# Memory and decode rows moved from a stage of their own into rounds of the prior stage

**Trace summary.** The page is one execution under the profiler, slowest core; times in us unless marked ns, Lnnn a source line. Parts: engine busy times, 40 slices in busy tenths (PEclk is TensorE's granted clock), DMA queues, the critical chain, the costliest instruction groups (busy, mean ns, idle before and its releaser), DMA issues.

```text
span 3350.3 us, 50950 instructions; the slowest of 8 cores (3306.5 to 3350.3 us)
## 1 busy us (share of the span) xinstructions
PE 3101.9 (93%) x18293; PEld 1552.8 (46%) x18609; DVE 1373.0 (41%) x2110; ACT 920.5 (27%) x1509; POOL 85.5 (3%) x137
## 2 busy tenths in 40 slices
PE   3599999789999999679999998999999999999998
PEld 2355554344444455334455453544444444444443
DVE  1476675335310244355756744522222222222333
ACT  1567775012301344202122125211111111111111
POOL 0000000000000000000010100000000000000000
PEclk8799999899999999889999998999999999999999
DMA  4773334865441100299999715732221213135553
GB/s 97 214 198 131 115 119 111 204 176 159 140 110 39 26 14 26 50 161 166 168 157 166 143 39 159 175 81 44 43 53 37 57 35 61 35 60 116 190 203 120
DMA packets 166916, 368.36 MB, mean 110 GB/s; under 512 B 80147, under 2 KB 115652, under 8 KB 147012
## 3 DMA queue, kind: packets, MB, share of 16 engines
q1 hardware_dynamic: 114712, 240.28, 25.3%
q0 software_dynamic: 49648, 108.00, 19.8%
q10 hardware_dynamic: 2312, 16.81, 1.2%
HBM read 398.84 MB, written 121.63 MB: 155 GB/s over the span
## 4 chain that ended last, share of the span: by engine, by line
PE 87%; DMA 5%; issue 2%; DVE 2%; ACT 2%; another core or an unknown queue 1%; SPq 0%; DVEq 0%; ACTq 0%; POOL 0%; POOLq 0%
PE bank L2451 20%; PE bank L1653 12%; PE bank L2575 7%; PE bank L2457 7%; PE bank L1176 6%; PE bank L548 5%; PE bank L985 5%; PE bank L514 5%; PE bank L991 4%; PE bank L979 2%; PE bank L977 2%; PE bank L1618 2%; PE bank L504 1%; PE bank L527 1%; PE bank L2087 1%
## 5 line engine op out<-in xcount | busy, mean ns | idle before, releaser
L1653 PE MATMUL bank<-hTo,ringA 128*128 128x512 bf16 x1886 | 436.8, 384 | 45.8 <-DMA ringA<-w 43.9
L2485 DVE TENSOR_TENSOR mg<-bank,sg 128x512 f32<-128x512 f32 (+1 forms) x240 | 140.7, 586 | 662.8 <-PE bank L2457 640.0
L2451 PE MATMUL bank<-hTo,ringA 128*128 128x512 bf16 x1498 | 346.8, 381 | 9.1 <-issue 7.0
L2451 PE MATMUL bank<-hTo,ringB 128*128 128x512 bf16 x1496 | 343.7, 379 | 2.3
L2470 ACT ACTIVATE sg<-bank 128x512 f32<-128x512 f32 (+1 forms) x240 | 122.9, 512 | 782.4 <-PE bank L2451 781.9
L1653 PEld LDWEIGHTS bank<-hTo,ringA 128*128 128x128 bf16 x1920 | 189.5, 99 | 266.0 <-issue 54.0
L2451 PEld LDWEIGHTS bank<-hTo,ringA 128*128 128x128 bf16 x1536 | 150.3, 98 | 188.8 <-issue 11.1
L2451 PEld LDWEIGHTS bank<-hTo,ringB 128*128 128x128 bf16 x1536 | 149.7, 98 | 179.4
L514 PE MATMUL bank<-khr,hr 128*128 128x512 bf16 x722 | 172.9, 379 | 6.1 <-DVE G L675 3.1
L548 PE MATMUL bank<-ringA,hTr 128*128 128x512 bf16 x764 | 173.2, 380 | 1.0 <-DVE khr L665 0.6
L1793 DVE TENSOR_TENSOR t2s<-bank,actA 64x512 f32<-64x512 f32 x192 | 132.3, 689 | 6.0
(11 more groups left out here) (410 smaller groups left out, 4284.9 us busy)
## 6 DMA issues: line engine op xcount, KB each, us to landing
xr<-xs SPq DMA_DIRECT2D x48, 1024.0 KB, 5.8
s_s<-c SPq DMA_DIRECT2D x72, 512.0 KB, 16.2
actA<-xs SPq DMA_DIRECT2D x32, 1024.0 KB, 6.8
Zs<-stg SPq DMA_DIRECT2D x69, 256.0 KB, 3.1
ringA<-w POOLq DMA_DIRECT2D x32, 512.0 KB, 20.5
y_own<-actA ACTq DMA_DIRECT2D x16, 1024.0 KB, 4.4
ringA<-wgm POOLq DMA_DIRECT2D x8, 1536.0 KB, 11.1
ringB<-wgm POOLq DMA_DIRECT2D x8, 1536.0 KB, 11.0
```

The source lines that it names most:

```text
L1653: m_ = te.matmul(b_main[x.gi % 3][:, :], lhsT=wch[:, n % 4, c, :], rhs=hTo[:, x.tb, c, :], start=c == 0, stop=c == NCH - 1)
L2451: m_ = te.matmul(bank[n % 4][:, 0:N], lhsT=wgt[k][:, br, c, :], rhs=rhs, start=c == 0, stop=c == NCH - 1)
L2485: d = br_ok.up(ve.tensor_tensor(out=dst[:, 0:N], in0=bank[4 + n % 4][:, 0:N], in1=sg[n % 3][:, 0:N], op=ALU.mult))
```

**Timings so far.**

| | before |
|---|---|
| median of 3 runs | 3355.02 us (3353.82 to 3751.07) |
| profiled execution, its own time | 3351.64 us |
| span of its slowest core (core 4) | 3350.3 us |
| spans of the 8 cores | 3306.5 to 3350.3 us |
| mean granted TensorE clock, core by core | 0.967 to 0.973 of full speed |
| TensorE matmul busy | 3101.9 us, 93% of the span |
| VectorE / ScalarE busy | 1373.0 us, 41% / 920.5 us, 27% |
| chain that ended last | TensorE 87%, DMA 5%, VectorE 2%, ScalarE 2%, issue 2% |
| TensorE's waits up to 800 us: first prior transposes | 16.6 us, for the normalised tile |
| TensorE's waits up to 800 us: memory multiplies | 21.7 us, for their weights |

**Task.**

```python
def _rmsnorm(x, g):
    xf = x.astype(jnp.float32)
    y = xf * lax.rsqrt(jnp.mean(xf * xf, axis=-1, keepdims=True) + EPS)
    return (y * g.astype(jnp.float32)).astype(x.dtype)
...
def _mem_kv(mem, g_mem, w_mem_kv):
    kv = _rmsnorm(mem, g_mem) @ w_mem_kv
    return kv.reshape(mem.shape[0], mem.shape[1], 2, MEM_HEADS, MEM_HD)


def _layer(x, mem_kv, gla_s0, swa_bufs, pos0, g_norm, w_in, w_alpha2, b_alpha, g_gla_out,
           w_proj_a, w_proj_b, w_proj_c, w_out):
    nbat, L, _ = x.shape
    h = _rmsnorm(x, g_norm)
    z = h @ w_in
...
    log_a = jax.nn.log_sigmoid((ga @ w_alpha2 + b_alpha).astype(jnp.float32)) / GLA_TAU
    o_a, gla_s = _gla(_heads(gq, GLA_HEADS, GLA_DK), _heads(gk, GLA_HEADS, GLA_DK),
                      _heads(gv, GLA_HEADS, GLA_DV), _heads(log_a, GLA_HEADS, GLA_DK), gla_s0)
...
    pos = pos0 + jnp.arange(L, dtype=jnp.int32)
    n_sh = SWA_GROUPS * SWA_HEADS
    q_b = _rope(_heads(sq, n_sh, SWA_HD), pos)
    k_b = _rope(_heads(sk, n_sh, SWA_HD), pos)
...
    sc = jnp.einsum('blhe,bmhe->bhlm', qm, mem_kv[:, :, 0].astype(jnp.float32))
    pm = jax.nn.softmax(sc, axis=-1)
    o_c = jnp.einsum('bhlm,bmhe->blhe', pm, mem_kv[:, :, 1].astype(jnp.float32)).reshape(nbat, L, MEM_W).astype(x.dtype)
    y_c = (o_c * jax.nn.silu(mr)) @ w_proj_c
...
    x = x + (g_a * y_a + g_b * y_b + g_c * y_c) @ w_out
    return x, gla_s, new_bufs
```

**Modification.** The stage of the memory and decode rows is gone. The rows are loaded in front of prior tiles 3, 4 and 5 into the lower part of `G` (not yet in use), normalised by ScalarE at the ends of rounds 0, 1 and 2, and transposed in rounds 1, 2 and 3 through the two banks that the pieces use from round 4 on. The memory multiplies stand in rounds 6 (keys, rows), 7 (keys, columns) and 10 (values), in the same two banks. Both weight halves go through `ringB`, one after the other. The transposed memory rows and the fp32 result share `wv0` with the tables, so the 8 table chunks now start at round 12 and take 4 rounds each; `wv0` is loaded after the last of them is stored. The fence behind the constants is a wait of three engines; SyncE and GpSimd do not wait there.

```diff
--- before.py
+++ after.py
@@ -228,130 +228,10 @@
...
-        fence()
...
-        def build_hT(rows, sizes, gt, hT):
...
-            hmT = sb(st, "hmT", [128, NCH, 256], BF16)
-            mk = sb(st, "mk", [128, 2, 1024], F32)
-            wbm = [sb(st, "wbm%d" % k, [128, NCH, 512], BF16) for k in range(2)]
-            wm_ld = [sig("wmem_landed0", "sw_dma"), sig("wmem_landed1", "sw_dma")]
...
-            build_hT(mem, [128, 128], gm, hmT)
...
-            memkv_gpsimd()
-            memkv_tensor()
-            memkv_vector()
-            memkv_sync()
-            fence()
-            build_hT(xsmp, [4], gn, hsT)
+        for eng in (te, ve, se):
+            eng.wait_ge(c_hw.sem, c_hw.b + c_hw.n)
+            eng.wait_ge(c_sw.sem, c_sw.b + c_sw.n)
+            eng.wait_ge(c_ms.sem, c_ms.b + c_ms.n)
...
+        NTAB = 2 * T // TW
+        MEM_K, MEM_KT, MEM_V, TAB0 = 6, 7, 10, 12
...
+            hmT = wv0[:, 0:8, :].rearrange("p c w -> p (c w)").rearrange("p (c t) -> p c t", t=256)
+            mk = tabs[:, 2048:4096].rearrange("p (i e) -> p i e", i=2)
+            mrows = [G[:, 4 * i:4 * i + 4, :].rearrange("p c w -> p (c w)") for i in range(3)]
+            msizes = [128, 128, 4]
+            ssm = sb(st, "ssm", [128, 3, 2], F32)
...
             def prior_sync():
-                pg_ld.land(sy.dma_start(out=gB[:], in_=gnr[0:1, :].to_broadcast([128, D])))
                 for n in range(NP):
+                    if n == 1:
+                        pg_ld.land(sy.dma_start(out=gB[:], in_=gnr[0:1, :].to_broadcast([128, D])))
                     if n >= 3:
                         sy.wait_ge(p_h.sem, p_h.b + n - 2)
+                    if n in (3, 4, 5):
+                        i = n - 3
+                        m_ld[i].land(sy.dma_start(out=mrows[i][0:msizes[i], :],
+                                                  in_=xsmp[:, :] if i == 2 else mem[i * 128:(i + 1) * 128, :]))
                     px_ld[n % 3].land(sy.dma_start(out=xr[:, n % 3, :], in_=tile_rows(n)))
                     if 4 <= n < 20:
                         sy.wait_ge(p_ev.sem, p_ev.b + 2 * n - 6)
                         ph_st[(n - 4) % 3].land(sy.dma_start(out=HB[19 - n], in_=hTr[:, (n - 4) % 3, :, :]))
-                    if n % 5 == 4 and n >= 9 and n < 49:
-                        ch = n // 5 - 1
-                        sy.wait_ge(tb_ok.sem, tb_ok.b + ch + 1)
-                        tb_st[0].land(sy.dma_start(out=CST[0, :, ch * TW:(ch + 1) * TW], in_=cs[:, 0, :]))
-                        tb_st[1].land(sy.dma_start(out=CST[1, :, ch * TW:(ch + 1) * TW], in_=cs[:, 1, :]))
+                    if n == MEM_V + 4:
+                        sy.wait_ge(mk_ev.sem, mk_ev.b + 6)
+                        mk_st.land(sy.dma_start(out=memkv_p.rearrange("(i p) e -> p i e", p=128), in_=mk))
+                    if n >= TAB0 + 8 and (n - TAB0) % 4 == 0:
+                        table_store((n - TAB0) // 4 - 2)
+                table_store(NTAB - 1)
+
+            def table_store(ch):
+                sy.wait_ge(tb_ok.sem, tb_ok.b + ch + 1)
+                tb_st[0].land(sy.dma_start(out=CST[0, :, ch * TW:(ch + 1) * TW], in_=cs[:, 0, :]))
+                tb_st[1].land(sy.dma_start(out=CST[1, :, ch * TW:(ch + 1) * TW], in_=cs[:, 1, :]))
 
             def prior_gpsimd():
                 pwa_ld.land(ge.dma_start(out=wga[:], in_=wga_d[:, :, :]))
                 rg_ld[0].land(ge.dma_start(out=wk[:], in_=w512(C_GK)))
-                for ch in range(2 * T // TW):
+                rg_ld[1].land(ge.dma_start(out=ringB[:], in_=wmkv[0]))
+                ge.wait_ge(mk_mm.sem, mk_mm.b + 4)
+                rg_ld[1].land(ge.dma_start(out=ringB[:], in_=wmkv[1]))
+                ge.wait_ge(mk_st.sem, mk_st.b + 16)
+                for ch in range(NTAB):
                     if ch:
                         ge.wait_ge(tb_v.sem, tb_v.b + TB_V * (ch - 1) + 4)
                     tb_io.up(ge.iota(ki[:], pattern=[[1, TW]], base=ch * TW, channel_multiplier=0))
                     if ch == 2:
+                        ge.wait_ge(mk_mm.sem, mk_mm.b + 6)
                         rg_ld[1].land(ge.dma_start(out=ringB[:], in_=w512(C_SK + 1024)))
                 for s in tb_st:
-                    ge.wait_ge(s.sem, s.b + 16 * (2 * T // TW))
+                    ge.wait_ge(s.sem, s.b + 16 * NTAB)
                 pwv_ld[0].land(ge.dma_start(out=wv0[:], in_=w512(C_GV)))
                 ge.wait_ge(p_h.sem, p_h.b + NP - 1)
                 pwv_ld[1].land(ge.dma_start(out=wv1, in_=w512(C_GV + 512)))
...
+            def mem_transposes(i):
+                te.wait_ge(m_nm.sem, m_nm.b + i + 1)
+                for q in range(4):
+                    g = 4 * i + q
+                    if g >= 2:
+                        te.wait_ge(m_ev.sem, m_ev.b + g - 1)
+                    for cc in range(4):
+                        c = q * 4 + cc
+                        t_ = te.transpose(b_g[g % 2][:, cc * 128:cc * 128 + msizes[i]],
+                                          mrows[i][0:msizes[i], c * 128:(c + 1) * 128],
+                                          identF[0:msizes[i], 0:msizes[i]])
+                    m_tr.up(t_)
+
+            def memkv_rows(cb):
+                te.wait_ge(rg_ld[1].sem, rg_ld[1].b + 16 * (cb + 1))
+                for i in range(2):
+                    for c in range(NCH):
+                        m_ = te.matmul(b_g[i][:, :], lhsT=hmT[:, c, i * 128:(i + 1) * 128], rhs=ringB[:, c, :],
+                                       start=c == 0, stop=c == NCH - 1)
+                    mk_mm.up(m_)
+
+            def memkv_columns():
+                for p in range(2):
+                    for h in range(2):
+                        for c in range(NCH):
+                            m_ = te.matmul(b_g[p][:, h * 256:(h + 1) * 256],
+                                           lhsT=ringB[:, c, (2 * p + h) * 128:(2 * p + h + 1) * 128], rhs=hmT[:, c, :],
+                                           start=c == 0, stop=c == NCH - 1)
+                    mk_mm.up(m_)
+
+            def mem_tensor(n):
+                if 1 <= n <= 3:
+                    mem_transposes(n - 1)
+                if n in (MEM_K, MEM_KT, MEM_V):
+                    te.wait_ge(m_ev.sem, m_ev.b + 12)
+                    te.wait_ge(p_ad.sem, p_ad.b + 4 * (n - GRP))
+                if n == MEM_K:
+                    memkv_rows(0)
+                    te.wait_ge(mk_ev.sem, mk_ev.b + 2)
+                elif n == MEM_KT:
+                    memkv_columns()
+                    te.wait_ge(mk_ev.sem, mk_ev.b + 4)
+                elif n == MEM_V:
+                    memkv_rows(1)
+                    te.wait_ge(mk_ev.sem, mk_ev.b + 6)
+
+            def mem_vector(n):
+                if 1 <= n <= 3:
+                    i = n - 1
+                    gt, hT = (gn, hsT) if i == 2 else (gm, hmT)
+                    for q in range(4):
+                        g = 4 * i + q
+                        ve.wait_ge(m_tr.sem, m_tr.b + g + 1)
+                        t0 = 0 if i == 2 else i * 128
+                        m_ev.up(ve.tensor_tensor(
+                            out=hT[:, q * 4:(q + 1) * 4, t0:t0 + msizes[i]],
+                            in0=b_g[g % 2][:, :].rearrange("p (c t) -> p c t", c=4)[:, :, 0:msizes[i]],
+                            in1=gt[:, q * 4:(q + 1) * 4].unsqueeze(2).to_broadcast([128, 4, msizes[i]]), op=ALU.mult))
+                elif n in (MEM_K, MEM_V):
+                    cb = 0 if n == MEM_K else 1
+                    for i in range(2):
+                        ve.wait_ge(mk_mm.sem, mk_mm.b + 4 * cb + i + 1)
+                        mk_ev.up(ve.tensor_copy(out=mk[:, i, cb * 512:(cb + 1) * 512], in_=b_g[i][:, :]))
+                elif n == MEM_KT:
+                    for p in range(2):
+                        ve.wait_ge(mk_mm.sem, mk_mm.b + p + 3)
+                        mk_ev.up(ve.tensor_copy(out=KMT[:, 2 * p:2 * p + 2, :],
+                                                in_=b_g[p][:, :].rearrange("p (h t) -> p h t", h=2)))
+                elif n == MEM_V + 1:
+                    ve.wait_ge(mk_ev.sem, mk_ev.b + 6)
+                    mk_ev.up(ve.tensor_copy(out=VM[:, :, :], in_=mk[:, :, 512:1024]))
+
+            def mem_norm(i):
+                m = msizes[i]
+                se.wait_ge(m_ld[i].sem, m_ld[i].b + 16)
+                a = m_na.up(se.activation(out=hr[0:m, 11, :], in_=mrows[i][0:m, :], func=AF.Square,
+                                          accum_out=ssm[0:m, i, 0:1]))
+                se.wait_ge(m_na.sem, m_na.b + a)
+                a = m_na.up(se.activation(out=ssm[0:m, i, 1:2], in_=ssm[0:m, i, 0:1], func=AF.Ln, scale=1.0 / D,
+                                          bias=epsc[0:m, 0:1]))
+                se.wait_ge(m_na.sem, m_na.b + a)
+                a = m_na.up(se.activation(out=ssm[0:m, i, 1:2], in_=ssm[0:m, i, 1:2], func=AF.Exp, scale=-0.5))
+                se.wait_ge(m_na.sem, m_na.b + a)
```

(54 more changed lines are left out.)

**Predicted.** TensorE was taken to bound the kernel from the first prior rounds on, after a start of mostly waiting; -80 + 22 + 6 + 17 + 2 = -33 us gave 3322 us, range 3303 to 3340 us.

**Outcome.** New time over old: 0.9971, so close to no change.

| | before | after |
|---|---|---|
| median | 3359.09 us (12 runs, lowest 3353.51) | 3347.07 us (12 runs, lowest 3342.86) |
| ratio of after to before | | 0.9971, 95% interval 0.9957 to 0.9985 |
| slowest core of the profiled execution | 3350.3 us | 3344.6 us |
| first key multiply, mean of 8 cores | 120.8 us | 56.9 us |
| end of the prior stage, mean of 8 cores | 597.0 us | 582.0 us |

The kernel is faster by 0.29%, about 10 us (5 to 14 us by the interval). The forecast was a gain of 33 us, a time of 3322 us in a range of 3303 to 3340 us, and the measured median lies above that range. The ratio leaves out a few executions in which a die ran slower, of either kernel; the medians contain them. The last three rows are read from the starts of instructions in the two profiled executions, a core at a time.

The account below looks back on a forecast made before the run.

Parts of the forecast that it names:

- The shift of the first loads: Start of the prior stage: loads begin right behind the constants, not at 85.68 us, moving everything behind forward about 80 us.
- the stage's own start would keep its 35 us: Prior stage, first tile request to first multiply: assumed still 35 us, so that the whole 80 us carries through.
- 4 MB of extra transfers: Rounds 0 to 2: added weights and rows in DMA queues already at share 0.81, within the 17 us shared with ScalarE.
- The price of rounds 0 to 3: ScalarE's row work, about 5 us in each of rounds 0 to 2, overlapping the extra transfers: together 17 us.
- The memory multiplies: Full TensorE rounds of the prior stage: three groups add about 22 us, plus 2 us waits per round, 6 us.
- The stage's last weight tiles: End of the prior stage: two weight tiles load late in one queue, both wanted in the last products, costing 2 us.
- the gain passes behind the stage unchanged: Stages behind the prior stage: no term for them, so the summed -33 us was taken as the whole kernel's gain.

**Why the prediction was wrong.**

**The shift of the first loads was right.** The forecast said that the first tile would be asked for at about 4 us, 80 us earlier. In the mean of the cores it was asked for at 83.9 us before and at 3.8 us after.

**That the stage's own start would keep its 35 us failed first.** From the first request to the first key multiply the mean core took 36.9 us before and 53.1 us after, 16.2 us more. The main cause: two weight tiles (the prior key weights and the first half of the memory weights, 2 MB each in on-chip memory) are now asked for beside the first rows of the kernel, where it was one tile before. On the slowest core the weights held 81.7% of the transfer engines' time from 4 to 40 us, and the row queue, which everything waits for, 20.2%. With the memory half asked for later, and nothing else changed, the first key multiply came 13.6 us earlier. The forecast had put 4 MB of extra transfers (this half, and the memory rows) down as a cost of the rounds, together with ScalarE's work, 17 us for both; but the 2 MB of weights fall ahead of round 0, where no work of any engine can hide them. The other 2.6 us were not isolated by a run. The trace has a candidate: the small constants ahead of the rows in their queue had all started by 7.5 us before (core 4), and beside the weights the last of them starts at 24.8 us (core 1). The Trainium skill, in "DMA: Bandwidth & Descriptors", section "Queues, rings and completion order", says that a DMA engine takes turns between the queues that have work, a packet at a time. The trace agrees: from 24 to 36 us the weight queue had 96 packets and the row queue 97, and the weights held the engines for 80.5% of the time, as one of their 16 KB packets took 1.66 us and an 8 KB row packet 0.40 us. Taking turns favours the long packets.

**The price of rounds 0 to 3 was too low.** The forecast was 17 us for ScalarE's work on the memory and decode rows (about 5 us a round) and the extra transfers together; the rounds alone became 23.8 us longer (51.8 for 28.0 us), and with the longer start the two come to 40.0 us. With ScalarE's four steps on each of those row tiles left out, 17.9 us of the 23.8 us went away. ScalarE's three times 4.7 us, 14 us, cost more than their own length, since they stand in the loop: at the end of a round, ahead of the small copy and the evacuations that TensorE needs in the next one. TensorE also waits for them directly, to transpose the rows (11.1 us in three waits on the slowest core), and the granted clock, at one of its two levels of 1.2 and 2.4 GHz, falls to 0.83 in the mean of rounds 0 to 2, so that the sixteen key multiplies of round 1 take 5.29 us where they take 3.63 us at full clock; without ScalarE's steps it was 1.00 there. The other 5.9 us are put down to the transposes of the three tiles, for which the sum had no term: they kept TensorE busy for 5.82 us on one core of that run, but no run leaves them out. The sum had transfers in these rounds instead, and the transfer engines were half idle there (a share of 0.50).

**The memory multiplies were nearly right, 3.5 us too high.** 22 us and 6 us of waits were forecast; together they took 24.5 us, and with them left out the rounds that had held them fell from 18.0 to 9.8 us. The waits at the groups looked at were about 1.2 us and not 2. **The stage's last weight tiles**, one of them asked for later than before, were given 2 us and cost none: asked for at 531 us, they were there when TensorE used them at 564 us. These two misses, 5.5 us together, went the other way than the rest and hid a part of it.

**The sum up to the end of the prior stage** is -80.1 + 16.2 + 23.8 + 24.5 = -15.6 us; the stage ended 15.0 us earlier (582.0 for 597.0 us).

**That the gain passes behind the stage unchanged failed too, by 6.6 us.** The stage of the core's own rows, which follows, became 6.6 us longer (507.4 for 500.8 us), nearly all of it before its gain row has landed (35.8 for 29.4 us). The two cores of a pair (0 and 1, 2 and 3, and so on) read at the same time there. Before, one core of each pair was 6.7 us ahead, so that for some us it read alone: the old first stage had parted the pairs by 3.7 us when they asked for the first prior tile, and the contended loads behind it brought that to 6.7 us at the first key multiply, where it stayed. Now the cores of a pair arrive within 1.7 us of each other (means of the four pairs). When loads that part the pairs by 4.9 us were put between the stages, 4.5 of the 6.6 us came back. Over the 24 pairs of the six profiled executions (both kernels and the four variants), those under 2 us apart waited 35.7 us for the gain row and first copy, and those over 4 us apart 30.3 us. The Trainium skill, in "HBM Reference", section "Specifications (TRN2)", says that two cores share the bandwidth of a memory domain and that a core alone reads well above its share. The trace agrees in direction: core 0, which was 7.7 us ahead, moved 321 GB/s in its first 25 us of the stage before, and 296 GB/s after, with the same loads. That leaves -15.0 + 6.6 = -8.4 us, within the interval of what was measured (5 to 14 us faster). The single profiled executions say less: from the end of the row stage to the end of the kernel the mean core took 2227 us before and 2233 us after, so that their ends are only 1.7 us apart. In the four variants of the changed kernel this stretch took 2227 to 2229 us, so it does not belong to the change as such; no cause for it was looked for, and it is left open.

**The main cause of the small result** is thus that 40.0 of the 80.1 us gained at the start were spent again: 16.2 us on a longer start (13.6 us of it the memory weights beside the first rows) and 23.8 us on longer rounds (17.9 us of it ScalarE's work on the memory and decode rows). Beside them stand the 24.5 us of multiplies that were known and the loss of about 6.6 us in the row stage. The waits of TensorE in the old first stage were waits for transfers and for ScalarE, and the work that they waited for moved along into the rounds.

**What to carry to other kernels.**

When a stage is folded into the one behind it, price its transfers at the first moment at which they are asked for: a large cast load that is wanted rounds later belongs behind the first rows, not beside them (one added wait brought the first key multiply forward by 13.6 us, and about 12 us reached the end of the kernel). Price added work of a helper engine in the loop that it joins, by what stands behind it in program order, and not by its busy time beside the bottleneck's. Here a stretch in which both cores of a pair read got slower when they arrived there together (6.6 us), so part of a gain ahead of such a stretch may be given back.

**What was not expected of the hardware.**

- A cast load of weights and a plain load of rows, asked for within 0.1 us of each other, share the engines by packets and not by time: 96 packets beside 97 from 24 to 36 us, but 1.66 us for a 16 KB packet of cast weights and 0.40 us for an 8 KB packet of rows. Over 36 us that was 81.7% against 20.2% of the engines' time, with 4.51 MB against 2.21 MB moved. With one weight half less, the rows' queue moved 5.79 MB in the same 36 us (on another core).
- Small packets suffered most from this here. From 8 to 16 us the row queue's 84 packets, all small ones of the constants, moved 0.00 MB while the weight queue's 81 packets held the engines for 93.0% of the time, and the rows stood behind them.
- A start in which all queues are full from the first us leaves the 8 cores close together (first key multiply between 55.8 and 57.7 us), while in the kernel before the first stage, with loads that each wait for an earlier step, and the contended start of the prior stage drew them apart (114.9 to 125.7 us). The lead within the pairs was the same 6.7 us 480 us later, at the next stage.
